# Seven block products in place of eight in the second product of two feed-forward layers

## The diff under test

- The down product of four hidden tiles (two pairs) is computed as a 2x2 block product in Strassen's way (Winograd's form): seven products in place of eight. Left blocks are the two row halves by the even and odd tile of each pair; right blocks are weights by even and odd tile and column half. It covers hidden tiles 0 to 15 of the first layer (4 groups) and 0 to 27 of the second (7 groups); the last 6 and 4 tiles stay as they were.
- Four of the seven left operands are sums of parts of the hidden tiles, made by VectorE (`f_sum`). Four of the seven right operands are sums of weight blocks, made by GpSimd in the raw buffers (`sums`). Each of the seven is then split in high and low: seven chunks of 128x1024 per group in place of four.
- Where an output block is the sum of several products, the products go on in the same bank (`part_tile` with `behind`), and the bank is added to or subtracted from the output after each (`part_out`): 14 of these per group.
- The hidden tiles are made two before and two behind each set of seven products; in the second layer the evacuation of the second tile before it is put inside the seven products (`late`).
- The whole weight stream stays; a group's four loads of 128x1024 use the three raw buffers and a fourth in the first layer, and four rows of the free `acc` in the second. GpSimd makes the low halves of the second layer's up chunks, VectorE those of all seven parts.
- At the start, the first rows of x are loaded ahead of the identity, squares are summed by one ScalarE operation per row tile, and the rows are not scaled before they are turned: they are multiplied by a diagonal matrix of the scales.
- Weight slots are handed out in the order in which they come free, and some buffers have other places.

```diff
-FFN1_GROUPS = groups_of(D_FF // P, [6, 6, 4, 6])
-FFN2_GROUPS = groups_of(D_FF2 // P, [6, 6, 5, 5, 5, 5])
+SEVEN = {1: 4, 2: 7}
+LAST = {1: D_FF // P - 4 * SEVEN[1], 2: D_FF2 // P - 4 * SEVEN[2]}
+HIDDEN = {1: 0, 2: D_FF // P}
+PRODUCTS = [("b11", 0, "u", (0, 0), 1), ("t1", 3, "l", (1, 1), 1), ("t2", 5, "u", (0, 1), -1),
+            ("b22", 6, "l", (0, 1), 1), ("t3", 4, "u", (1, 1), -1), ("b21", 1, "c", (0, 0), 1),
+            ("t4", 2, "u", (1, 0), 1)]
+PARTS = {"b11": (0, 0), "b22": (1, 1), "b21": (1, 0), "t1": (0, 0), "t3": (0, 1), "t2": (1, 1), "t4": (1, 0)}
+SUMS = ["t1", "t3", "t2", "t4"]
+LATE_AT = 3
...
+        f_hi = self.end
+        f_lo = f_hi + 22 * 1024
+        self.f_hi = place("f_hi", f_hi, [3, 7, S // 2], F32R)
+        self.f_lo = place("f_lo", f_lo, [3, 7, S // 2], F32R)
+        self.raw_more = place("raw_more", self.end, [CH])
         self.ft = place("ft", self.end, [2, S])
-        f_hi, f_lo = at + 4 * TT * D, at + 4 * TT * D + 4 * 2 * 6 * S
...
+            if CHUNKS[n][0] == "down 2" and self.h_from != ("norm", 3):
+                return
...
+    def by_seven(self, layer, g):
+        held = {part: self.next_chunk(f"down {layer}") for part in PARTS}
+        bank_of = {}
+        for q, (part, _, bank, (row, n), _) in enumerate(PRODUCTS):
+            for p in range(2):
+                t = self.t
+                self.t += 1
+                self.part_tile(t, ("part_out", layer, g, q, p), held[part], bank_of.get((bank, p)))
+                bank_of[bank, p] = t
+                to = layer, 2 * row + p, n
+                self.part_out(layer, q, p, t, self.written.get(to))
+                self.written[to] = t
+                if p == 1 and q == LATE_AT and self.late_tile:
+                    self.ff_out(*self.late_tile)
+                    self.late_tile = None
+                if p == 1:
+                    self.freed[held[part]] = t
+                    self.bring(1)
+        self.turn_banks()
...
-    def up1(self, g, t0, nt):
-        for j in range(2 * t0 if g else AHEAD, 2 * (t0 + nt)):
-            yield from self.by_column("up 1", self.up_out if j % 2 else self.gate_out, 1, f0=j // 2)
-    def up2(self, g, t0, nt):
-        done = 0 if g else AHEAD
-        yield from self.by_column("up 2", self.ff_out, nt - done, f0=t0 + done)
-    def ffn(self, layer, groups, up, down_out):
-        self.ffn_begin(layer)
+    def up1(self, first, end):
+        for j in range(max(2 * first, AHEAD), 2 * end):
+            finish(self.by_column("up 1", self.up_out if j % 2 else self.gate_out, 1, f0=j // 2))
+    def up2(self, first, end):
+        for f in range(max(first, AHEAD), end):
+            late = f == end - 1 and (f % 4 == 1 or f == 4 * SEVEN[2] + 2)
+            finish(self.by_column("up 2", self.ff_out, 1, f0=f, late=late))
+    def ffn(self, layer, up, down_out):
         if layer == 1:
             first = [(self.up_out if j % 2 else self.gate_out, j // 2) for j in range(AHEAD)]
         else:
             first = [(self.ff_out, f) for f in range(AHEAD)]
         finish(self.first_halves(f"up {layer}", 2 * layer - 1, first))
         self.second_halves(2 * layer - 1)
-        for g in range(len(groups) + 1):
-            if g < len(groups):
-                finish(up(g, *groups[g]))
-            else:
-                self.last_up = self.t
-                self.exp_ln_tables()
-            if g:
-                t0, nt = groups[g - 1]
-                last = g == len(groups)
-                rows = self.by_row(f"down {layer}", down_out, nt, src=("f", layer, t0, g - 1), tile_by_tile=last,
-                                   tag=(g - 1,), late=(2, 3) if last and layer == 1 else ())
-                for n, _ in enumerate(rows):
-                    if last and layer == 1 and n in (4, 5):
-                        self.turn(2, n - 4)
-                    if last and layer == 1 and n == 5:
-                        self.down1_late(2)
-                    if last and layer == 1 and n == 6:
-                        self.scale_late(2)
+        up(0, 4)
+        for g in range(1, SEVEN[layer]):
+            up(4 * g, 4 * g + 2)
+            self.by_seven(layer, g - 1)
+            up(4 * g + 2, 4 * g + 4)
+        t0, nt = 4 * SEVEN[layer], LAST[layer]
+        up(t0, t0 + 3)
+        self.by_seven(layer, SEVEN[layer] - 1)
+        self.late_gain(layer)
+        up(t0 + 3, t0 + nt)
+        self.last_up = self.t
+        self.exp_ln_tables()
+        rows = self.by_row(f"down {layer}", down_out, nt, src=("f", layer), tile_by_tile=True,
+                           late=(2,) if layer == 1 else (), begun=2 if layer == 1 else 4, once=True)
+        for n, _ in enumerate(rows):
+            if layer == 1 and n in (4, 5):
+                self.turn(2, n - 4)
+            if layer == 1 and n == 5:
+                self.down1_late(2)
+            if layer == 1 and n == 6:
+                self.scale_late(2)
...
+        elif what == "b11":
+            w, t0 = row0
+            loads = list(range(len(RAWS), len(RAWS) + 4))
+            RAWS.extend((layer, w, P * (t0 + t), 1, cols(0, 2 * 512)) for t in (0, 2, 1, 3))
+            names = list(PARTS)
+            for part in names:
+                RAW_OF[n + names.index(part)] = loads
+            for m, part in zip(loads, ("t2", "t2", "t4", "t4")):
+                RAW_END[m] = n + names.index(part)
+        else:
+            continue
+        for j, m in enumerate(RAW_OF[n]):
+            if what in PARTS and layer == "down 2":
+                slot = NRAW + 1 + j
+            elif j == 3:
+                slot = NRAW
+            else:
+                slot = turn % NRAW
+                turn += 1
+            RAW_SLOT.append(slot)
+            RAW_BEFORE.append(owner.get(slot))
+            RAW_NTH.append(RAW_SLOT.count(slot))
+            owner[slot] = m
...
-ON_POOL = [n % 5 == 4 for n in range(len(CHUNKS))]
+ON_POOL = [c[1] not in PARTS and (n % 5 == 4 or c[0] == "up 2" and n not in GUESTS) for n, c in enumerate(CHUNKS)]
...
+        self.load("x0_load0", k.x0[:, 0, :], self.x_rows()[:, 0, :])
         self.load("got_ident", k.con[:, 0:first], k.consts[:, 0:first])
-        self.load("x0_load0", k.x0[:, 0, :], self.x_rows()[:, 0, :])
         self.load("got_vec", k.vec[:, :], k.vectors)
...
+    def part_tile(self, t, key, n, behind):
+        k = self.k
+        _, layer, g, q, p = key
+        part = PRODUCTS[q][1]
+        hi, lo = (a.rearrange("p (k c) -> p k c", k=2) for a in k.halves_of(n))
+        if behind is None:
+            o = self.take_linear(t)
+        else:
+            self.wait_ge("lin_dve", k.dve_count[behind])
+            b = k.core_bank["tile", t] = k.core_bank["tile", behind]
+            self.ends[b] = [("lin_dve", k.dve_count[t])]
+            o = k.banks[b]
+        rows = slice(P * p, P * p + P)
+        for j in range(2):
+            pair = 2 * g + j
+            self.wait_ge("f_lo_made", f_count(layer, 2 * pair + 1))
+            self.chunk_ready(n)
+            in_hi, in_lo = (a[:, pair % 3, part, rows] for a in (k.f_hi, k.f_lo))
+            self.nc.tensor.matmul(o[:, :], in_hi, hi[:, j, :], start=(behind is None and j == 0), stop=False,
+                                  skip_group_check=True)
+            self.nc.tensor.matmul(o[:, :], in_lo, hi[:, j, :], start=False, stop=False, skip_group_check=True)
+            done = self.nc.tensor.matmul(o[:, :], in_hi, lo[:, j, :], start=False, stop=(j == 1),
+                                         skip_group_check=True)
+        done.then_inc(k.sem["lin_done"], 1)
...
+            if stage:
+                self.wait_ge("scaled_dve", q - TT + 1)
+                self.wait_ge("scaled_act", q - TT + 1)
+            else:
+                self.wait_ge("diag_made", i + 1)
             for j in range(4):
-                m = self.nc.tensor.transpose(bank[:, P * j:P * j + P], rows[:, P * (4 * half + j):P * (4 * half + j + 1)],
-                                             k.C("ident"))
+                block, columns = rows[:, P * (4 * half + j):P * (4 * half + j + 1)], bank[:, P * j:P * j + P]
+                if stage:
+                    m = self.nc.tensor.transpose(columns, block, k.C("ident"))
+                else:
+                    m = self.nc.tensor.matmul(columns, block, k.gs[:, 0, P * i:P * i + P], start=True, stop=True)
...
     def x0_squares(self, i):
         self.wait_ge(f"x0_load{i}", 16)
-        for n in range(2):
-            self.square(1, i, n, self.k.x0[:, i, HALVES[n]])
+        k = self.k
+        self.wait_ge("squares", self.squares)
+        self.squares += 2
+        scratch = k.gs[:, 1:3, :].rearrange("p n s -> p (n s)")
+        self.act(scratch, k.x0[:, i, :], ACT.Square, accum_out=k.stat[:, 1, 2, i:i + 1]).then_inc(k.sem["squares"], 2)
...
+        if CHUNKS[n][1] in PARTS:
+            for j, raw in enumerate(k.raw_parts(n)):
+                done = self.act(k.halves_of(n)[0][:, HALVES[j]], raw, ACT.Copy)
```

(159 more changed lines are left out.)

247 lines of the change are left out of this document (149 added, 98 removed).

## The program it belongs to

```python
# first block, after its mixer
h = rms_norm(x, norm_ffn_pre)
f = (silu(h @ w_ffn_gate) * (h @ w_ffn_up)) @ w_ffn_down     # 512x2816 @ 2816x1024
x = x + rms_norm(f, norm_ffn_post)
...
# second block, after its mixer
h2 = _rmsnorm(x, g_ffn_2)
x = x + square(relu(h2 @ w_ff1_2)) @ w_ff2_2                 # 512x4096 @ 4096x1024
return _rmsnorm(x, g_final_2)
```

## The kernel as it stood

| | us |
|---|---|
| median of 3 runs | 1535.94 (1534.96 to 1538.45) |
| the profiled execution, its own time | 1537.77 |
| its span in the profile | 1536.0 |
| PE busy | 1476.8 (96%) |
| DVE busy | 702.5 (46%) |
| ACT busy | 623.6 (41%) |
| POOL busy | 135.0 (9%) |
| mean granted TensorE clock | 0.99 |

### One profiled run, no edit

The page is one execution under the profiler, slowest core; times in us unless marked ns, Lnnn a source line. Parts: engine busy times, 40 slices in busy tenths (PEclk is TensorE's granted clock), DMA queues, the critical chain, the costliest instruction groups (busy, mean ns, idle before and its releaser), DMA issues.

```text
span 1536.0 us, 17747 instructions
## 1 busy us (share of the span) xinstructions
PE 1476.8 (96%) x7194; PEld 1179.8 (77%) x7194; DVE 702.5 (46%) x1145; ACT 623.6 (41%) x1186; POOL 135.0 (9%) x74
## 2 busy tenths in 40 slices
PE   6999999999999999999999997999899999999998
PEld 5877777666677788888888886877668888888886
DVE  5445543546532754332323255487634534334343
ACT  7333332555533464221313244455665433133222
POOL 0101111010001201010100101000001001000100
PEclk9999999999999999999999998999999999999999
DMA  6332132111121614222323212232103323233321
GB/s 217 101 100 71 63 110 96 31 53 42 56 70 60 226 55 137 96 96 83 110 83 114 92 55 84 82 110 69 41 14 106 101 72 120 68 97 110 96 69 55
DMA packets 38273, 135.01 MB, mean 88 GB/s; under 512 B 4896, under 2 KB 5280, under 8 KB 37936
## 3 DMA queue, kind: packets, MB, share of 16 engines
q1 hardware_dynamic: 38192, 133.88, 26.6%
HBM read 131.76 MB, written 2.10 MB: 87 GB/s over the span
## 4 chain that ended last, share of the span: by engine, by line
PE 86%; DVE 7%; ACT 5%; issue 1%; DMA 1%; SPq 0%; DVEq 0%; ACTq 0%
PE bank L1234 13%; PE bank L1236 12%; PE bank L1235 12%; PE bank L1286 9%; PE bank L1287 9%; PE bank L1288 9%; PE bank L1267 3%; PE bank L1269 3%; PE bank L1268 3%; DVE w_lo L2046 2%; PE bank L1475 1%; PE bank L1501 1%; PE bank L1253 1%; PE bank L1255 1%; PE bank L1254 1%
## 5 line engine op out<-in xcount | busy, mean ns | idle before, releaser
L1234 PE MATMUL bank<-h_hi,w_hi 128*128 128x512 f32 x848 | 333.6, 393 | 0.8 <-DVE cat L2503 0.7
L1235 PE MATMUL bank<-h_hi,w_lo 128*128 128x512 f32 x848 | 330.7, 390 | 0.0
L1236 PE MATMUL bank<-h_lo,w_hi 128*128 128x512 f32 x848 | 330.5, 390 | 0.0
L1600 ACT ACTIVATE w_hi<-w_raw 128x1024 fp32r<-128x1024 f32 (+2 forms) x227 | 229.7, 1033 | 246.4 <-PE bank L1288 190.2
L2046 DVE TENSOR_TENSOR w_lo<-w_raw,w_hi 128x1024 fp32r<-128x1024 f32 (+1 forms) x182 | 228.3, 1266 | 181.9 <-ACT w_hi L1600 181.7
L2545 POOL TENSOR_TENSOR w_lo<-w_raw,w_hi 128x1024 fp32r<-128x1024 f32 (+2 forms) x45 | 107.7, 2393 | 1076.3 <-ACT w_hi L1600 1076.3
L1234 PEld LDWEIGHTS bank<-h_hi,w_hi 128*128 128x128 f32 x848 | 159.6, 188 | 38.7 <-issue 5.4
L1236 PEld LDWEIGHTS bank<-h_lo,w_hi 128*128 128x128 f32 x848 | 159.5, 188 | 33.4
L1235 PEld LDWEIGHTS bank<-h_hi,w_lo 128*128 128x128 f32 x848 | 159.6, 188 | 32.3
L1286 PE MATMUL bank<-w_hi,f_hi 128*128 128x512 f32 x432 | 168.2, 389 | 0.0
L1288 PE MATMUL bank<-w_lo,f_hi 128*128 128x512 f32 x432 | 168.1, 389 | 0.0
(11 more groups left out here) (256 smaller groups left out, 2025.0 us busy)
## 6 DMA issues: line engine op xcount, KB each, us to landing
w_raw<-in_wstream SPq DMA_DIRECT2D x224, 512.0 KB, 3.4
x<-in_x SPq DMA_DIRECT2D x8, 512.0 KB, 6.5
w_k<-in_w_k SPq DMA_DIRECT2D x1, 2048.0 KB, 8.4
w_v<-in_w_v SPq DMA_DIRECT2D x1, 2048.0 KB, 8.8
w_raw<-in_wstream SPq DMA_DIRECT2D x8, 256.0 KB, 2.8
out<-acc SPq DMA_DIRECT2D x8, 256.0 KB, 2.1
w_raw<-in_wstream SPq DMA_DIRECT2D x2, 444.0 KB, 4.4
con<-in_constants SPq DMA_DIRECT2D x1, 712.0 KB, 10.3
```

The costliest lines, as they stand in the source:

```text
L1234: self.nc.tensor.matmul(o, hi[:, j, cols], in_hi[:, j, :], start=(j == 0), stop=False)
L1235: self.nc.tensor.matmul(o, lo[:, j, cols], in_hi[:, j, :], start=False, stop=False)
L1236: done = self.nc.tensor.matmul(o, hi[:, j, cols], in_lo[:, j, :], start=False, stop=(j == nk - 1))
L1600: return self.nc.scalar.activation(out, in_, function, **how)
```

## Expected

TensorE, without a gap in both feed-forward stages, was taken as the bound. 1535.9 - 29.7 (matmuls) + 5.5 (new waits) - 1.5 (start) = about 1510 us, between 1502 and 1523, with 88% for faster, 7% for slower.

## Measured

Run time went down by 0.92%.

| | us |
|---|---|
| before, median of 4 runs | 1536.12 (1534.96 to 1538.45) |
| after, median of 4 runs | 1523.21 (1519.71 to 1523.89) |
| ratio after / before | 0.9908, 95% interval 0.9886 to 0.9930 |
| span of the profiled executions | 1536.0 and 1522.1 |

The kernel became 12.9 us faster; 1510 us was forecast, and the time lies at the very edge of the range of 1502 to 1523 us. First the page of the kernel after: the busy line, and three of the 40-slice lines (the second layer's feed-forward stage is slices 32 to 40).

The account below looks back on a forecast made before the run.

Parts of the forecast that it names:

- The matmuls, -29.7 us: Feed-forward stages: seven block products need 84 matmuls, eight 96; over 4 + 7 groups 132 fewer at 0.225 us, -29.7 us.
- The new waits, +5.5 us, 0.5 on each group: Feed-forward groups of both layers: 0.5 us of new waits put on each group, +5.5 us.
- inside the seven products it is tight: Seven products of a group: 84 matmuls last 18.9 us; evacuations and seven slots' splits ask 9.6 + 9.0 us of VectorE.
- strongest way to the other side: Weight-sum chain holds up evacuations; TensorE waits 3 us or more per group if GpSimd and VectorE slow each other: 1540 us.
- VectorE's load, 29 us of 40.5 per group: Second-layer group: VectorE's evacuations, splits, squares and sums take 29 us, TensorE needs 40.5 us, so it fits on average.
- The start, -1.5 us: Start of the kernel: a shorter chain, one operation per row tile and a small diagonal, gives about 1.5 us.

## Looking back

### Why the prediction was right in direction and short in size

The kernel became 12.9 us faster, and half of the forecast gain of 26 us did not come. The main cause of this outcome is that 132 matmuls (29.7 us) were taken from a TensorE that had no gaps, and that 23.1 us of them went again in the second feed-forward layer, where TensorE waited for VectorE. Two causes share that loss about evenly. That the time still fell at the edge of the forecast range is in part luck: 6 to 8 us came from a part of the change that had no term in the sum.

**The matmuls, -29.7 us: right.** 132 matmuls at 0.225 us. In the first layer 9.4 of 10.8 us arrived. In the second they did not show until both causes of waiting, told below, were taken away: then the stage took 323.0 us, against 340.5 before and 321.6 by the count.

**The new waits, +5.5 us, 0.5 on each group: the step that failed.** It was a mere guess put on all eleven groups alike. The first layer lost 1.4 us over four groups; it has 276 matmuls per group, 62 us, to hide VectorE's work in, against 180 in the second, which would explain the difference but was not tried. The second layer lost 23.1 us over seven, 3.3 us on each, in two places:

- *Order.* In six groups VectorE's work for one hidden tile, in five of them with two weight splits behind it, 4.5 to 5.7 us in a row without blocking, stood ahead of the evacuation of the fifth of seven products, and the seventh accumulates on in the fifth's bank. TensorE waited 10.2 us in all, of which 1.7 are a square that took 2.50 us in place of 0.83 beside a weight split on GpSimd. With that tile put one product further back, and no instruction added or taken, those six waits vanished and the kernel took 1514.3 us, 9 us less. The prediction looked at the right place ("inside the seven products it is tight") but weighed sums of busy time, 18.6 of 18.9 us; what decided was which instruction stood in front of the one evacuation that a later product needed.
- *Blocking.* While GpSimd added weight blocks, VectorE's instructions with both operands in SBUF slowed down: beside the sums a 128x512 one went from 0.69 to as much as 1.8 us, a 128x256 one from 0.42 to 1.4. At the start of the stage, where the first group's parts, sums and hidden tiles all had to be made at once, VectorE was busy 15.9 of 16 us, and one gap of 8.8 us came of it, with 4.6 us at half the clock behind it. With GpSimd's sums cut to 8 of 512 columns (part of the weights left out) the gap was 1.1 us and the stage 8.4 us shorter. With the full sums made by VectorE instead it was 6.2 us: what counts there is the time that the sums take from VectorE, by blocking it or as its own work. With GpSimd writing constants in place of most of each sum it was 3.6 us, and ScalarE had waited 2.7 us for a sum just before, so up to 2.5 us may be the wait for GpSimd and not the blocking. By the medians the kernel with sums of 8 columns gained only 2.8 us (1520.4), with ranges that overlap, so the size rests on the stage's own time and on the pair 1514.3 and 1504.7 us (the tile moved back, with full sums and with sums of 8 columns).

The prediction had named this blocking, as its strongest way to the other side, "3 us or more" on each group. The second layer did lose 3.3 us on each, but only some 8 of its 23.1 us went with the full sums, nearly all of that in the first of its groups; the repeated wait was one of order. The Trainium skill, on the page "SBUF — State Buffer", section "Who interferes with whom", says that a VectorE instruction with two SBUF inputs contends with a GpSimd instruction that reads SBUF, not with one that only writes it, and that one with at most one SBUF input does not contend (outside the modes in which it uses two ports). The runs agree in all three: weight splits from two SBUF operands took 982 ns on average with the full sums and 703 with fills that kept GpSimd busy about as long; evacuations from PSUM stayed at 683.

**VectorE's load, 29 us of 40.5 per group: right only for instructions that nothing blocks.** With full sums on GpSimd VectorE was busy 41.5 us longer in all than with sums of 8 columns (892.7 and 851.2 us), 5.9 us more per group, so about 35 of 40.5. On average that is still not the limit: with the late tile moved, VectorE was as busy (892.3 us) and the six waits were gone. In the first group it was. With 56 more instructions on VectorE in GpSimd's place the kernel took 1524.5 us, about as before that exchange, and VectorE was busy 6.7 us less, so the number of its instructions does not set the time.

**The start, -1.5 us: right.** The first products of the h rows began 1.5 us earlier.

**What the sum left out: the slot order, -6 to -8 us.** The change also hands weight slots out in the order in which they come free, in the whole kernel. The prediction gave it no term. Alone on the kernel before it gave 1529.2 us, ratio 0.9960 (0.9943 to 0.9977). This omission hid part of the other error. If the slot order gives as much in the kernel after, which was not measured, the terms add up: -29.7 - 1.5 - 7.7 + 1.4 + 23.1 = -14.4, where the two profiled executions differ by 13.9 and the medians by 12.9. Less slot order and start, the seven products themselves, as placed, gave only about 4 us.

With it two waits between 430 and 560 us, for `w_lo` and `h_lo`, shrank from 4.9 to 0.9 us, and the granted clock from 480 to 530 us was 1.00 in place of 0.93.

Open: how the gap at the start divides between blocking and the wait for GpSimd, whether the higher clock from 480 to 530 us follows from the shorter waits, and what the slot order gives in the kernel after.

### What to carry to other kernels

When work is moved off a saturated engine onto others, their busy shares do not price it: find in program order the evacuation that a later product needs (one that accumulates on in the same bank), and see what long piece stands in front of it; moving that piece by one step was worth 9 us, nearly a third of the 29.7 us that the saved matmuls are worth. Work handed to GpSimd that reads SBUF is not free for VectorE if VectorE reads both operands from SBUF at the same time: here each 128x512 sum on GpSimd cost VectorE 0.74 us (41.5 us over 56), about the 0.69 us that VectorE takes to do it itself. And price each part of a change that touches the whole kernel, the slot order too.

### What the runs showed of the hardware

- 56 sums of 128x512 on GpSimd cost VectorE more than doing them itself: 892.7 us busy beside them, 886.0 with 56 instructions more. A weight split on GpSimd slows VectorE as well: beside one of 2.39 us a VectorE square took 2.50 us in place of 0.83. GpSimd pays as well: such a sum took 1.65 us on average beside VectorE's work and 1.28 at its shortest.
- GpSimd that only fills SBUF (519 ns for 504 columns) left VectorE's splits at 703 ns.
- After 8.8 us without work TensorE's matmuls came 0.43 us apart instead of 0.23 for 4.6 us, which is about 2 us lost on top of the gap.
- Times of the same kernel lay up to 9.7 us apart (1527.1 to 1536.8 with the slot order alone; the profiled one, at 1536.8, had a clock of 0.97 from 260 to 430 us where the kernel after had 1.00): differences of a few us are better read from a stage between two marks in the trace.
